# Dilated attention scores from unsplit fp32 keys and queries, two heads on the two halves of TensorE's rows

## The diff under test

Keys and queries of group A are no longer split. A pair of heads is 128 columns wide and is transposed at once, in fp32: ten tiles of keys and ten of queries for a pair, in place of thirty tiles for each head. The keys of head 0 of a pair then lie on rows 0 to 63 and those of head 1 on rows 64 to 127. Scores are plain fp32 matmuls over 64 rows, one for each block, alternating between the two heads; each head has its own PSUM buffer. The steps go by head pairs: 36 steps, each with two heads. The scores of the next step wait until both heads of this step are masked. The tiles of probabilities, of their transposes and of outputs get four buffers in place of three, two and two. The loads wait for the transposes of a pair and no longer for GpSimd. Group B is prepared as before, from the same functions at other places.

```diff
     HP, STEPS = NHA // 2, NT0 + 1
-    LAST = NHA * STEPS
+    PAIRS = HP * STEPS
...
-    NGR = STEPS
+    NGR = 6
...
-        qT, kT, kL = m.sb("qT", [P, 2, T], F32R), m.sb("kT", [P, 2, KW], F32R), m.sb("kL", [P, 2, KW], F32R)
+        far_k, far_q = m.sb("far_k", [P, 2, 4, WIN]), m.sb("far_q", [P, 2, 4, WIN])
+        parts_k = m.sb("parts_k", [P, NKVB, NT, 4, HD], F32R)
+        qT, kT = m.sb("qT", [P, 2, T]), m.sb("kT", [P, 2, KW])
         v_far, v_sam = m.sb("v_far", [P, NT0, NHA, VW]), m.sb("v_sam", [P, 2, NHA, VW])
-        far_q = m.sb("far_q", [P, 4, WIN], F32R)
-        s, pT = m.sb("s", [P, 3, 2, WIN]), m.sb("pT", [P, 2, 4, P])
-        ob = m.sb("ob", [P, 2, STEPS, 2, BW])
+        s, pT = m.sb("s", [P, 4, 2, WIN]), m.sb("pT", [P, 4, 4, P])
+        ob = m.sb("ob", [P, 4, STEPS, 2, BW])
         warm = m.sb("warm", [P, 1])
...
+        def steps_of(m):
+
+            p, i = divmod(m, STEPS)
+            return [(2 * m + head, 2 * p + head, i, head) for head in range(2)]
...
-                    sp.wait_ge(q_lo, 2 * hp - 2)
+                    sp.wait_ge(turned, NGR * (hp - 1))
                 sp.dma_start(k[:, :, at], k_dram[:, cols].rearrange("(t p) n -> p t n", p=P)).then_inc(k_loaded[hp], 16)
...
-            for h in range(NHA):
-                cols = slice(h % 4 * HD, (h % 4 + 1) * HD)
-                pool.wait_ge(k_hi, h + 1)
-                pool.tensor_tensor(parts_k[:, h % 2, :, 2, :], k[:, :, cols], parts_k[:, h % 2, :, 0, :].bitcast(F32), ALU.subtract
-                                   ).then_inc(k_lo, 1)
-                pool.wait_ge(q_hi, h + 1)
-                pool.tensor_tensor(parts_q[:, h % 2, :, 1, :], q[:, :, cols], parts_q[:, h % 2, :, 0, :].bitcast(F32), ALU.subtract
-                                   ).then_inc(q_lo, 1)
             for kv in range(NKVB):
...
-            def split_hi(h):
-                cols = slice(h % 4 * HD, (h % 4 + 1) * HD)
-                act.wait_ge(k_loaded[h // 2], 16)
-                if h >= 2:
-
-                    act.wait_ge(turned, NGR * (h - 1))
-                for c in range(2):
-                    step = act.copy(parts_k[:, h % 2, :, c, :], k[:, :, cols])
-                step.then_inc(k_hi, 1)
-                act.wait_ge(q_loaded[h // 2], 16)
-                act.copy(parts_q[:, h % 2, :, 0, :], q[:, :, cols]).then_inc(q_hi, 1)
-
...
-            def keep_turned(h, i):
-                n = NGR * h + i
+            def keep_turned(hp, i):
+                n = NGR * hp + i
                 what, t0, w = turns(i)
                 act.wait_ge(turned, n + 1)
-                if i == 0 and h >= 2:
-
-                    act.wait_ge(scores_ready, STEPS * (h - 1))
-                if what == 2:
-                    if t0 < NT0:
-
-                        if h:
-                            act.wait_ge(scores_ready, STEPS * h - 1)
-                        act.copy(far_q[:, :, t0 * P // 4:(t0 + w) * P // 4], gp[n % 2][:, 0:w * P].rearrange("p (m c) -> p c m", c=4))
-                    act.copy(qT[:, h % 2, t0 * P:(t0 + w) * P], gp[n % 2][:, 0:w * P]).then_inc(turn_kept, 1)
+                if i == 0 and hp >= 2:
+
+                    act.wait_ge(scores_ready, STEPS * (hp - 1))
+                if t0 < NT0:
+                    act.copy(*far_copy(hp, i))
+                if what:
+                    act.copy(qT[:, hp % 2, t0 * P:(t0 + w) * P], gp[n % 2][:, 0:w * P]).then_inc(turn_kept, 1)
                     return
                 c = SAMPLE if t0 == NT0 else PAD + t0 * P
-                if t0 < NT0:
-                    act.copy(*far_copy(h, i))
...
-                        keep_turned(h + 1, j)
+            for n, h, i, _ in steps_of(0):
+                exp(n, h, i)
+            for m in range(PAIRS):
+                p, i = divmod(m, STEPS)
+                if m + 1 < PAIRS:
+                    for n, h, at, _ in steps_of(m + 1):
+                        exp(n, h, at)
+                if p + 1 < HP:
+                    if i < NGR:
+                        keep_turned(p + 1, i)
+                    if p + 2 == HP and i == 7:
+                        split_hi_b(0)
                 else:
                     if i == 0:
                         split_hi_b(1)
                     for j in turns_b_at(i):
                         keep_turned_b(j)
...
+
+                    dve.wait_ge(stored[h % 4], 64 * (h // 4))
+                dve.wait_ge(scores_ready, n // 2 + 1)
+                if n >= 4:
+
+                    dve.wait_ge(tp_ready, n - 3)
...
-                if n >= 3 and n % 3 == 1:
-                    keep_o(n // 3 - 1)
-            keep_o(LAST // 3 - 1)
+                if n >= 4:
+
+                    dve.wait_ge(pv_ready, n - 3)
+                dve.tensor_copy(pT[:, n % 4].rearrange("p c t -> p (c t)"), tp[n % 2][:]).then_inc(pT_kept, 1)
+
+            def keep_o(m):
+
+                for n, h, i, head in steps_of(m):
+                    dve.wait_ge(pv_ready, n + 1)
+                    dve.tensor_copy(ob[:, h % 4, i - 2:i + 1, :, 0:VW],
+                                    op[head][:, 0:6 * VW].rearrange("p (s x d) -> p s x d", x=2, d=VW)).then_inc(o_kept, 1)
+
+            for n, h, i, _ in steps_of(0):
+                mask(n, h, i)
+            for m in range(PAIRS):
+                if m + 1 < PAIRS:
+                    for n, h, i, _ in steps_of(m + 1):
+                        mask(n, h, i)
+                keep_pT(2 * m)
+                keep_pT(2 * m + 1)
+                if m and m % 3 == 0:
+                    keep_o(m - 1)
+            keep_o(PAIRS - 1)
...
-            def turn(h, i):
-                n = NGR * h + i
+            def turn(hp, i):
+                n = NGR * hp + i
                 what, t0, w = turns(i)
-                pe.wait_ge(q_lo if what == 2 else k_lo if what else k_hi, h + 1)
+                pe.wait_ge((k_loaded, q_loaded)[what][hp], 16)
                 if n >= 2:
 
                     pe.wait_ge(turn_kept, n - 1)
                 for t in range(w):
-                    if what == 2:
-                        src = parts_q[:, h % 2, t0 + t].rearrange("p a d -> p (a d)")
-                    elif what == 0:
-                        src = parts_k[:, h % 2, t0 + t, 0:2].rearrange("p a d -> p (a d)")
-                    else:
-                        src = parts_k[:, h % 2, t0 + t, 2:4].rearrange("p a d -> p (a d)")
-                    mm = pe.transpose(gp[n % 2][:, t * P:(t + 1) * P].bitcast(F32R), src, ident[:])
+                    mm = pe.transpose(gp[n % 2][:, t * P:(t + 1) * P], (k, q)[what][:, t0 + t, hp % 2 * P:(hp % 2 + 1) * P], ident_f[:])
                 mm.then_inc(turned, 1)
...
-            def scores(n):
-                h, i = divmod(n, STEPS)
-                b = h % 2
+            def scores(m):
+                p, i = divmod(m, STEPS)
+                b = p % 2
                 if i == 0:
-                    pe.wait_ge(turn_kept, NGR * (h + 1))
-                if n >= 2:
-
-                    pe.wait_ge(masked, n - 1)
+                    pe.wait_ge(turn_kept, NGR * (p + 1))
+                if m:
+
+                    pe.wait_ge(masked, 2 * m)
                 for x in range(2):
-                    near_keys = slice(SAMPLE, SAMPLE + WIN) if i == NT0 else slice(i * P, i * P + WIN)
-                    hi, lo = kT[:, b, near_keys], kL[:, b, near_keys]
-                    if i == NT0:
-                        rows = qT[:, b, S0 + x * P:S0 + (x + 1) * P]
-                    elif x == 0:
-                        rows = qT[:, b, i * P:(i + 1) * P]
-                    else:
-                        g, c = divmod(i, 4)
-                        rows = far_q[:, c, g * P:(g + 1) * P]
-                        hi, lo = far_k[:, b, c, :], far_l[:, b, c, :]
-                    out = sc[n % 2][:, x * WIN:(x + 1) * WIN]
-                    pe.matmul(out, rows, hi, start=True, stop=False)
-                    mm = pe.matmul(out, rows, lo, start=False, stop=True)
+                    for n, h, _, head in steps_of(m):
+                        of = slice(head * HD, (head + 1) * HD)
+                        keys = kT[of, b, SAMPLE:SAMPLE + WIN] if i == NT0 else kT[of, b, i * P:i * P + WIN]
+                        if i == NT0:
+                            rows = qT[of, b, S0 + x * P:S0 + (x + 1) * P]
+                        elif x == 0:
+                            rows = qT[of, b, i * P:(i + 1) * P]
+                        else:
+                            g, c = divmod(i, 4)
+                            rows, keys = far_q[of, b, c, g * P:(g + 1) * P], far_k[of, b, c, :]
+                        mm = pe.matmul(sc[n % 2][:, x * WIN:(x + 1) * WIN], rows, keys, start=True, stop=True)
                 mm.then_inc(scores_ready, 1)
 
...
+                    pe.wait_ge(o_kept, 2 * (n // 6) - 1 + head)
                 for x in range(2):
-                    c = (2 * (n % 3) + x) * VW
+                    c = (2 * (i % 3) + x) * VW
                     for j in range(2):
```

(157 more changed lines are left out.)

24 lines of the change are left out of this document (2 added, 22 removed).

## What the kernel has to compute

```python
DILATED_PATTERNS = ((128, 1), (512, 4), (2048, 16))        # window, dilation; 8 heads of 64
...
    s = jnp.einsum('bnqrhd,bnkrhd->bnrhqk', qb, kb, preferred_element_type=F32) * (Dh ** -0.5)
    s = jnp.where(valid[None, :, None, None], s, NEG)
    mx = jnp.max(s, axis=-1, keepdims=True)
    p = jnp.exp(s - mx)
    den = jnp.sum(p, axis=-1, keepdims=True)
    o = jnp.einsum('bnrhqk,bnkrhd->bnqrhd', (p / den).astype(v.dtype), vb, preferred_element_type=F32)
...
    w = jax.nn.softmax(jnp.stack(lses, 0), axis=0)          # the three branches, weighted
```

## The kernel as it stood

| what | value |
|---|---|
| time, median of 3 runs | 1652.41 us (1646.43 to 1657.32) |
| the profiled execution: its own time, its span | 1652.98 us, 1651.2 us |
| TensorE busy, of the span | 1491.4 us, 90% |
| VectorE, ScalarE, GpSimd busy | 1184.6, 925.7, 292.8 us |
| mean TensorE clock granted | 0.946 of full speed |
| dilated stage: first and last scores | 356.5 and 517 us |

### Profiler output for the unedited kernel

How to read it: one execution, slowest core, us unless ns; L and a number is a source line. 1 busy time by engine, 2 the same in 40 slices (tenths; PEclk the granted TensorE clock), 3 DMA queues, 4 the chain that set the end, 5 groups by cost and what they waited for, 6 DMA issues and landing times. The chain is left out here.

```text
span 1651.2 us, 24952 instructions
## 1 busy us (share of the span) xinstructions
PE 1491.4 (90%) x8126; PEld 1218.2 (74%) x8126; DVE 1184.6 (72%) x1935; ACT 925.7 (56%) x1418; POOL 292.8 (18%) x337
## 2 busy tenths in 40 slices
PE   7899999969988999997999539999999999999964
PEld 2678778759987787786888427888888888888731
DVE  2875666647765888796443458889989998998848
ACT  2412112168875877785222118887887888788721
POOL 1311101122111345432000011111111111110043
PEclk9899999979998999998999759999999999999987
DMA  9644464374754312112224466999999999999675
GB/s 350 235 153 158 133 202 154 112 229 92 174 119 118 143 59 91 59 53 62 98 93 152 153 229 224 399 405 405 405 405 399 407 403 407 401 410 398 258 254 217
DMA packets 177734, 380.59 MB, mean 230 GB/s; under 512 B 34046, under 2 KB 86638, under 8 KB 177652
## 3 DMA queue, kind: packets, MB, share of 16 engines
q1 hardware_dynamic: 164932, 333.90, 56.4%
q0 software_dynamic: 7680, 27.28, 4.5%
q10 hardware_dynamic: 5040, 18.35, 2.8%
HBM read 320.26 MB, written 59.23 MB: 230 GB/s over the span
## 5 line engine op out<-in xcount | busy, mean ns | idle before, releaser
L2243 DVE TENSOR_TENSOR exp_w_lo<-ahead_raw,exp_w_hi 128x1024 fp32r<-128x1024 f32 x376 | 438.1, 1220 | 52.0 <-ACT exp_w_hi L2179 47.7
L2179 ACT CAST exp_w_hi<-ahead_raw 128x1024 fp32r<-128x1024 f32 x376 | 367.8, 1050 | 51.5 <-PEq L1811 29.3
L685 PE MATMUL prj_pp<-prj_w_hi,prj_hT_hi 128*128 128x512 f32 (+1 forms) x400 | 152.0, 380 | 7.8 <-DVE prj_w_lo L207 7.8
L685 PE MATMUL prj_pp<-prj_w_lo,prj_hT_hi 128*128 128x512 f32 (+1 forms) x400 | 148.6, 371 | 0.0
L685 PE MATMUL prj_pp<-prj_w_hi,prj_hT_lo 128*128 128x512 f32 (+1 forms) x400 | 148.2, 370 | 0.0
L2140 POOL COPY exp_rows<-route_tokens 128x1 int32 (+1 forms) x30 | 34.3, 1143 | 443.9 <-PE exp_txp L2305 443.9
L2321 PE MATMUL exp_pa<-exp_w_hi,exp_xT_hi 128*128 128x512 f32 x256 | 104.5, 408 | 5.0 <-DVE exp_xT_lo L2247 5.0
L1372 DVE CUSTOM_DVE_ANT_0 gqa_s<-gqa_sc,gqa_zero 128x1024 f32<-128x1024 f32 (+1 forms) x80 | 83.8, 1059 | 32.8 <-PE gqa_sc L1480 26.6
L2321 PE MATMUL exp_pb<-exp_w_hi,exp_xT_hi 128*128 128x512 f32 x256 | 102.1, 399 | 3.8 <-DVE exp_w_lo L2243 3.8
L2321 PE MATMUL exp_pa<-exp_w_hi,exp_xT_lo 128*128 128x512 f32 x256 | 102.1, 399 | 0.0
L2321 PE MATMUL exp_pb<-exp_w_lo,exp_xT_hi 128*128 128x512 f32 x256 | 101.9, 398 | 0.0
(11 more groups left out here) (343 smaller groups left out, 3528.2 us busy)
## 6 DMA issues: line engine op xcount, KB each, us to landing
ahead_raw<-in_w SPq DMA_DIRECT2D x376, 512.0 KB, 5.9
prj_ring<-in_w_ada SPq DMA_DIRECT2D x32, 512.0 KB, 5.1
y<-exp_y ACTq DMA_DIRECT2D x32, 512.0 KB, 7.1
prj_ring<-in_w_adaf SPq DMA_DIRECT2D x16, 512.0 KB, 4.9
y<-ahead_raw SPq DMA_DIRECT2D x5, 1536.0 KB, 10.2
plain_w_lo<-in_w_in SPq DMA_DIRECT2D x7, 1024.0 KB, 13.5
plain_w_hi<-in_w_ada SPq DMA_DIRECT2D x6, 1024.0 KB, 15.8
prj_x<-in_x_all SPq DMA_DIRECT2D x10, 512.0 KB, 4.2
```

Of the source, the lines that this page charges most:

```text
L685: mm = pe.matmul(pp[PLACE_OF[t, n] % 4][:, 0:hi - lo], a[:, b, k, :], w[:, k, lo:hi], start=(k == 0 and w is w_hi and a is hT_hi), stop=(k ...
L2179: act.copy(w_hi[:, to, :], src).then_inc(hi_done, 1)
L2243: dve.tensor_tensor(w_lo[:, to, :], raw_at(e, c)[0], w_hi[:, to, :].bitcast(F32), ALU.subtract).then_inc(lo_done, 1)
```

## Measured

About level: a run takes 0.31% less time than it did.

Over 20 runs of each the changed kernel took 1645.55 us (1643.75 to 1650.11) and the kernel before 1652.28 us; the ratio is 0.9969, with a 95% interval of 0.9959 to 0.9978. So it is 0.3% or 6.7 us faster. The forecast was 1633 us, 19 us less than before, so this is about a third of it; the time lies inside the stated range of 1618 to 1654. The profiled execution has a span of 1645.1 us against 1651.2.

The account below looks back on a forecast made before the run. The prediction took TensorE to bound the dilated stage. Its terms, -18 - 6 - 3 + 6 = -21 us, gave 1631 us; with a little allowed for the scores' new wait on both masks it said 1633 us, range 1618 to 1654.

Parts of the forecast that it names:

- Six microseconds less ahead of the first scores: Start of the dilated stage: no key split and six transpose groups, not nine, before the first scores; 6 us less.
- 160 transposes fewer, 18 us: TensorE in the dilated stage: 240 transposes become 80, at 0.115 us each, so 18 us less.
- 6 us more for the scores: Score matmuls in plain fp32: 1.07 us a pair against 0.90, over 36 steps, so 6 us more.
- 3 us at 490 us: Dilated stage near 490 us, TensorE 4.7 us idle and at clock 0.74: this stretch may shrink by 3 us.
- The new wait of the scores on both masks: Scores of the next step wait until both heads are masked; a little time allowed, no separate size given.
- The halves overlap: five slots of 213 ns: Score matmuls on two row halves overlap: eight instructions in order take five slots of 213 ns, 1.07 us a pair.
- The strongest objection: Score matmuls: halves do not overlap in fp32, a pair takes 1.71 us, 29 us more in all, about 1655 us.

## Afterwards

### Why the prediction was wrong

**The main cause.** The forecast took TensorE's time for the stage's time. From the first value product to the last the changed kernel is 18.7 us faster, but it starts the first one 7.9 us later and waits 10.4 us longer behind the last, so the whole stage is 0.5 us shorter. The larger loss is at the end. TensorE did end earlier, at 512.5 us in place of 523.9, but the stage ends when its last stores have landed, and the gap from TensorE's last product to the next stage grew from 6.3 to 16.7 us. Half of the growth is a 2 MB store of zeros, queued behind the last stores: issued ahead of them, it made the gap 11.4 us and the changed kernel 5.6 us faster, while in the kernel before the same edit changed nothing (ratio 0.9993, interval 0.9981 to 1.0005), since TensorE's longer work had hidden it there. The other half is for the most part that with steps by pairs two heads finish together and 924 KB of their outputs, not 462, are left for the end: with the zeros early and the second pair's transposes two steps later the gap was 11.5 us, and with 528 KB left, 7.8. The last 1.5 us to the 6.3 of the kernel before were not looked into.

**"Six microseconds less ahead of the first scores."** The prediction took 6 us off the time because the keys are no longer split and six groups of transposes, not nine, lie ahead of the first scores. The step failed. The first scores did come earlier, 11.8 us after the first load's issue in place of 16.0, but nothing follows from them until the values are there. In the kernel before, the first value product starts 22.8 us after that issue; in the changed kernel with the second pair's transposes two steps later, which takes the wait for keys away, it starts at 23.2, after a wait of 1.6 us for the last load of values. Work taken away ahead of a load's landing was worth nothing. TensorE also ran longer at the lower clock: the granted clock is 0.50, the level of 1.2 GHz, until about 370 us in the changed kernel, where TensorE had stood idle for 5.6 us, and until about 363 us in the kernel before.

**What the forecast left out at the front.** The transposes of the second pair start in the first pair step, but its keys are queued behind all loads of values; in the kernel before the transposes of the second head needed keys that had come with the first load. In the changed kernel TensorE waited 5.6 us for the second pair's keys, and the first values started 7.9 us later than before. With these transposes two steps later the first values started at 23.2 us in place of 30.7, the stage was 6.4 us shorter and the time 1641.4 us.

**"160 transposes fewer, 18 us", "6 us more for the scores", "3 us at 490 us".** These are TensorE's own terms, 15 us less in sum. The direction of each holds, but the first and the last were mis-sized, one too large and the other too small. From the first value product to the last the changed kernel needs 142.1 us in place of 160.8, 18.7 less. These lines of the kernel before, and the last of the changed kernel, give the parts:

```profile
398.06 0.36 PE L1078 MATMUL dil_sc<-dil_kT,dil_qT 128*128 128x256 f32 x1
437.57 0.88 PE L1039 MATMUL dil_gp<-kv_ident,dil_parts_k 128*128 128x128 f32 x8
488.56 0.37 PE L1078 MATMUL dil_sc<-dil_kT,dil_qT 128*128 128x256 f32 x1
503.65 0.36 PE L1078 MATMUL dil_sc<-dil_kT,dil_qT 128*128 128x256 f32 x1
```

```profile
400.29 0.70 PE L1038 MATMUL dil_sc<-dil_kT,dil_qT 64*128 64x256 f32 x4
```

Transposes fell from 240 to 80, as said. But the price of 0.115 us was too high: eight of a head's transposes start from 437.57 us on and the next product at 438.29, 0.09 us each. Two heads took 38.6 us (398.06 to 436.66) and a pair takes 36.6 (400.29 to 436.87). Steps without these transposes take 1.82 and 3.82 us, so the transposes are 5.8 of the 38.6 us and 2.2 of the 36.6: 3.6 us less a pair, 14.4 in all and not 18. The scores hold: a pair step takes 3.82 us against 3.64, 36 x 0.18 = 6.5 us more. At 490 us the three steps from 488.56 to 503.65 took 15.1 us, and the same three steps of the head ahead of it 6.0 (469.29 to 475.24). So 9.1 us were lost there and not 3; in the changed kernel every pair step from 473 to 503 us takes 4.2 us, and nothing is lost. The parts give 14.4 - 6.5 + 9.1 = 17.0 of the 18.7 us. The other 1.7 lie in the cut: ahead of its first value product the changed kernel has already made the scores of six steps of a head and the transposes of four steps' probabilities, the kernel before of four and two. The new wait of the scores on both masks, for which the forecast allowed a little, shows once, with 1.7 us, and that is ahead of the first values.

**"The halves overlap: five slots of 213 ns."** The prediction had the eight score instructions of a pair step take five slots of 0.213 us, 1.07 us. The sum was met (1.06), by another way: two score instructions start within 0.02 us of each other, and four such pairs follow one another. With both products of head 0 named ahead of those of head 1 the time from the first values to the last was 142.3 us, against 142.1, and the trace has head 1's near scores start ahead of head 0's far ones. The strongest objection, that the halves don't overlap in fp32 and the kernel takes 1655 us, did not come true.

**The order in which the products start.** The Trainium skill, "TensorE: Matmul & The Clock Gate", Part 3: Packing small matmuls, says that products on different row groups run at the same time; the trace agrees, with two starts at 435.72 us. It also says that "MATMULs are pc-monotone in start AND end". The trace of the kernel that names near, far of head 0 and then near, far of head 1 has all near ones start first, then the far ones. If the engine was given them as the kernel names them, the measurement goes against that sentence; a trace doesn't tell whether the engine or a last step of the build put them so, and this stays open.

**Behind the stage.** 5.0 of the 6.1 us between the two spans are neither in the forecast nor in the changed code. 3.9 of them lie in the output stage: from its first TensorE instruction to its last it takes 166.9 us in the kernel before and 163.0 in the changed one. There VectorE waits for a row of modulation values to land. The kernel before, and the changed one:

```profile
L1727 DVE TENSOR_TENSOR route_x<-out_yp,out_g 128x512 f32<-128x512 f32 x4 | 2.8, 688 | 16.8 <-DMA out_a<-mods 10.3 <-PE out_yp L1789 6.5
```

```profile
L1687 DVE TENSOR_TENSOR route_x<-out_yp,out_g 128x512 f32<-128x512 f32 x4 | 2.7, 687 | 13.1 <-DMA out_a<-mods 8.0 <-PE out_yp L1749 5.1
```

In the kernel before, the granted clock also falls to 0.50 for 3.4 us, after TensorE had stood idle from 910 us on, behind this wait; in the changed kernel, with the shorter wait, it stays at 1.00:

```profile
912.00:914.00 2.00, 1.47 (x4) 1.18 (x5) 1.90 (x3) 0.00 (x0) 0.00 (x0) 0.58 0.00 0
```

The wait is 2.3 us longer there, and 3.4 us at half the clock cost another 1.7 by estimate, which is about the 3.9.

The wait is 10.3 and 10.6 us in the two kernels with steps by single heads and 7.9 to 8.3 in the six with steps by pairs, and the output stage takes 166.9 and 168.8 us in the two and 162.4 to 163.3 in the six, so it goes with the change and is no chance of one run. Why the transfer lands sooner there was not found and stays open. The whole stretch behind the dilated stage is less even: 1121.0 and 1124.3 us in the two, 1113.8 to 1120.2 in the six.

What bears the explanation out as a whole is the kernel with all three mends: the zeros early, the second pair's transposes later and the near stores in parts. Its gap is 7.8 us, its first values start at 22.9, and its stage takes 173.7 us in place of 189.9. So 16.2 of the 21 us in the forecast's sum were there, once the two ends of the stage were freed. That it took 1630.99 us, and the sum had said 1631, is luck: the rest of the gain is 1.7 us ahead of the stage and 3.1 behind it in the profiles, for which the forecast had no term, and the 6 us of the first scores are not among them.

### What to carry to other kernels

Before a faster engine is credited with the end of a stage, look up what the stage's last wait is for, and list what will be in the DMA queues at the new, earlier time: a store that was hidden behind 13 us of work becomes a wait when those are gone, and putting it ahead of the last outputs cost nothing here. At the front, ask which load lands last and who needs it first; time saved ahead of that moment is not saved. When steps are made larger (two heads in place of one), the outputs that are left after the last step grow with them, so store the parts that are ready earlier.

### What the runs showed of the hardware

- The fp32 matmuls of 64 rows each, on the two halves of TensorE's rows, start in pairs, within 0.02 us; eight instructions of 256 columns take 1.06 us in all. In the closing stage, where fp32 products use all 128 rows, two instructions of 512 columns start every 0.86 us, so one of 256 costs about 0.215 by that, and eight in a row would be 1.72 (an estimate).
- The order in which the kernel names the two halves' products made no difference (142.3 against 142.1 us), and in the trace they did not start in the named order.
- Outputs of two heads, stored in rows of 264 bytes, landed at 80 to 92 GB/s in the stretches of 2 us from 510 to 516 (the changed kernel with the zeros early and the second pair's transposes later), with DMA engines that are shown more than full (1.40, 1.38); such rows of one head alone went at 208 GB/s at 0.97, from 526 to 528 us in the kernel before. The Trainium skill, "DMA: Bandwidth & Descriptors", Specifications, gives 512 bytes as the least transfer for full rate, with a read-modify-write below. Both cases lie below it, so the size alone doesn't tell them apart; that rows of neighbouring heads disturb each other in DRAM is a guess that was not tried.
